# A two-block transformer/SSD kernel: earlier normalisation, three-product scores, a reordered scan step, a halved last tile, and unread TensorE products between the two modulation sums

**Profiler page.** How to read it: one execution, slowest core, us unless ns; L and a number is a source line. 1 busy time by engine, 2 the same in 40 slices (tenths; PEclk the granted TensorE clock), 3 DMA queues, 4 the chain that set the end, 5 groups by cost and what they waited for, 6 DMA issues and landing times.

```text
span 1775.6 us, 21870 instructions
## 1 busy us (share of the span) xinstructions
PE 1704.5 (96%) x7952; PEld 1373.8 (77%) x7952; DVE 723.1 (41%) x1075; ACT 706.6 (40%) x947; POOL 784.7 (44%) x608
## 2 busy tenths in 40 slices
PE   3899998999999999999999999999999999999997
PEld 1677788888888889877777787888887788888885
DVE  5455725111110025577777677776113222222002
ACT  2455535322223344424434544545223433333232
POOL 2333233544446653543444343344444344444663
PEclk7899999999999999999999999999999999999998
DMA  8344311322223323332222232222223222222331
GB/s 328 131 168 152 132 60 52 126 93 91 91 75 89 96 84 119 120 107 95 83 107 96 85 116 84 96 83 86 104 85 142 83 95 95 95 95 69 91 96 63
DMA packets 53104, 184.55 MB, mean 104 GB/s; under 512 B 5904, under 2 KB 6160, under 8 KB 52656
## 3 DMA queue, kind: packets, MB, share of 16 engines
q1 hardware_dynamic: 53040, 183.67, 30.1%
HBM read 179.39 MB, written 4.26 MB: 103 GB/s over the span
## 4 chain that ended last, share of the span: by engine, by line
PE 90%; DVE 6%; ACT 1%; DMA 1%; issue 1%; POOL 0%; SPq 0%; DVEq 0%; ACTq 0%
PE PR L533 26%; PE PR L537 26%; PE PR L534 25%; PE AX L868 2%; PE PR L544 1%; PE PR L546 1%; PE PR L545 1%; DMA cond<-wcond 1%; PE AX L615 1%; PE AX L644 1%; PE AX L872 1%; PE AX L628 1%; DVE macc L1481 1%; DVE st L1801 1%; PE AX L557 1%
## 5 line engine op out<-in xcount | busy, mean ns | idle before, releaser
L468 POOL TENSOR_TENSOR wlo<-raw,whi 128x512 fp32r<-128x512 f32 (+1 forms) x594 | 775.2, 1328 | 932.5 <-ACT whi L952 932.3
L952 ACT ACTIVATE whi<-raw 128x1024 fp32r<-128x1024 f32 x288 | 302.0, 1051 | 169.8 <-PE PR L537 151.1
L533 PE MATMUL PR<-h3h,whi 128*128 128x512 f32 x608 | 245.6, 404 | 0.0
L534 PE MATMUL PR<-h3l,whi 128*128 128x512 f32 x608 | 240.4, 395 | 0.0
L537 PE MATMUL PR<-h3h,wlo 128*128 128x512 f32 x608 | 154.1, 395 | 0.0
L533 PE MATMUL PR<-h4h,whi 128*128 128x512 f32 x352 | 140.5, 399 | 0.0
L534 PE MATMUL PR<-h4l,whi 128*128 128x512 f32 x352 | 139.9, 398 | 0.0
L537 PEld LDWEIGHTS PR<-h3h,wlo 128*128 128x128 f32 x608 | 114.2, 188 | 27.6
L533 PEld LDWEIGHTS PR<-h3h,whi 128*128 128x128 f32 x608 | 114.4, 188 | 26.5 <-issue 1.2
L534 PEld LDWEIGHTS PR<-h3l,whi 128*128 128x128 f32 x608 | 114.4, 188 | 26.3 <-issue 1.0
L534 PE MATMUL PR<-fl,whi 128*128 128x512 f32 x330 | 130.5, 396 | 0.0
(11 more groups left out here) (284 smaller groups left out, 2921.4 us busy)
## 6 DMA issues: line engine op xcount, KB each, us to landing
raw<-w SPq DMA_DIRECT2D x224, 512.0 KB, 3.5
cond<-wcond SPq DMA_DIRECT2D x48, 512.0 KB, 4.7
raw<-w SPq DMA_DIRECT2D x32, 384.0 KB, 3.1
raw<-w SPq DMA_DIRECT2D x32, 320.0 KB, 2.9
abc_a<-acum_rows SPq DMA_DIRECT2D x8, 512.0 KB, 4.1
abc_b<-acum_rows SPq DMA_DIRECT2D x8, 512.0 KB, 4.0
x<-xin SPq DMA_DIRECT2D x1, 2048.0 KB, 8.2
x_keep<-x SPq DMA_DIRECT2D x1, 2048.0 KB, 7.3
```

The lines of the kernel that those rows point to most:

```text
L468: ins = pool.tensor_tensor(wlo[:, j, a:a + n], raw[:, j, a:a + n], whi[:, j, a:a + n], ALU.subtract)
L533: pe.matmul(bank, whi[:, j, w], oh[:, k0 + k, :], start=first and i == 0, stop=False)
L534: pe.matmul(bank, whi[:, j, w], ol[:, k0 + k, :], start=False, stop=False)
L952: act.activation(whi[:, j, :], raw[:, j, :], ACT.Copy).then_inc(hi_ready, 1)
```

**Timings so far.**

| | before |
|---|---|
| median of 3 runs | 1779.57 us |
| profiled execution, its own time | 1777.39 us |
| its span | 1775.6 us |
| TensorE busy | 1704.5 us (96%) |
| VectorE, ScalarE, GpSimd busy | 723.1, 706.6, 784.7 us |
| mean granted TensorE clock, whole span | 0.983 |
| granted clock 0 to 20, 20 to 40, 40 to 60, 60 to 80 us | 1.00, 0.64, 0.51, 1.00 |
| TensorE busy in those stretches | 8.34, 3.33, 14.10, 20.00 us |
| DMA in the first two of them | 334 and 359 GB/s |
| TensorE's last product ends, last store issued | 1762.9, 1773.5 us |
| TensorE busy in 760 to 1320 us (the scan) | 547.89 of 560 us |

**Computes.**

```python
def first_block(x, c, ...):
    mod = silu(c) @ w_cond + b_cond              # 1024 -> 6 * 1024
    shift_m, scale_m, gate_m, shift_f, scale_f, gate_f = split(mod)
    h = rmsnorm(x, g_mix_pre) * (1 + scale_m) + shift_m
    q, k, v, u = split(h @ w_in)                 # 8 heads of 64; u is 512 wide
    attn = stick_breaking_attention(q, k, v)     # z = q.k / 8, strictly causal, sums of log(1 - sigmoid(z))
    mix = concat([attn, pooling_mixer(u, w_pool, pool_scale)]) @ w_out
    x = x + gate_m * rmsnorm(mix, g_mix_post)
    h = rmsnorm(x, g_ffn_pre) * (1 + scale_f) + shift_f
    return x + gate_f * rmsnorm((silu(h @ w_gate) * (h @ w_up)) @ w_down, g_ffn_post)

def second_block(h, ...):
    h = h + hybrid_mixer(rmsnorm(h), ...)        # chunked SSD scan over 32 heads, a short convolution, w_o
    h = h + swiglu(rmsnorm(h), w_gate, w_up, w_down)
    return rmsnorm(h, final_norm_w)
```

**Modification.** Start: the w_cond blocks come in another order, ahead of x, which comes after the first four; two of them (8 and 9) are multiplied by silu(c) on TensorE directly instead of on VectorE; the bias is put into PSUM by a product with the identity; x times the reciprocal norm is made between the last three blocks on VectorE (`norm_x`), so that after the modulation only a scale and a shift are left, which VectorE writes as the high part directly; ScalarE makes the full value and VectorE and GpSimd the low part; the first unit runs its products in the order high x high, low x high, high x low. Between the two column sums, TensorE runs two fp32 products of x into bank 2 of AX (nothing reads them) after each of six steps of VectorE. Attention: q and k are split into high and low parts, the scores are three fp32r products, and VectorE adds the mask to PSUM (`mask`) in place of the constant product. Scan: VectorE's product of decays and scores stands ahead of the last convolution part and the state update. End: the sum for the last feed-forward's norm is moved behind that layer's first unit; the last down tile is done in two halves of 256 tokens, each with its own sum, norm and store.

```diff
+FIRST_COND = (8, 0, 9, 1, 2, 3, 4, 5, 6, 7, 10, 11, 12, 13, 14, 15)
+DIRECT = (8, 9)
...
+            sp.dma_start(vec[:, :], vecs[:, :]).then_inc(s_vec, 16)
+            sp.dma_start(con[:, :], cons[:, :]).then_inc(s_con, 16)
+            for at in range(RING):
+                load_cond(FIRST_COND[at], at)
             sp.dma_start(x[:, :, :], xin[:, :, :]).then_inc(s_x, 16)
-            sp.dma_start(con[:, :], cons[:, :]).then_inc(s_con, 16)
-            sp.dma_start(att[:, :, :], atts[:, :, :]).then_inc(s_con, 16)
-            for n in range(RING):
-                load_cond(n, n)
-            with sp.Fori(0, 2) as i:
-                for j in range(RING):
-                    load_cond(RING * i + (RING + j), j)
+            for at in range(RING, 2 * KT):
+                load_cond(FIRST_COND[at], at % RING)
             def load_in(u):
                 kind, p = QKVU[u]
                 load_unit(u, u % RING, w8_at(4 * int(p) + "qkvu".index(kind)))
-            load_in(0)
-            for n in range(12, 16):
-                load_cond(n, n % RING)
-            for u in range(1, RING):
+            for u in range(RING):
                 load_in(u)
-            sp.dma_start(wp[:, :, :], wpool[:, :, :]).then_inc(s_con, 16)
+            sp.dma_start(att[:, :, :], atts[:, :, :]).then_inc(s_att, 16)
+            sp.dma_start(wp[:, :, :], wpool[:, :, :]).then_inc(s_wp, 16)
...
-            def unit(u, j, oh, ol, k0, n, bank, first=True, last=True, each=None, order=None):
+            def unit(u, j, oh, ol, k0, n, bank, first=True, last=True, each=None, order=None, late=False):
                 pe.wait_ge(hi_ready, u + 1)
-                for i, k in enumerate(order or range(n)):
+                for i, k in enumerate(order or range(n - late)):
                     if each is not None:
                         pe.wait_ge(*each(k))
                     w = slice(k * P, (k + 1) * P)
                     pe.matmul(bank, whi[:, j, w], oh[:, k0 + k, :], start=first and i == 0, stop=False)
                     pe.matmul(bank, whi[:, j, w], ol[:, k0 + k, :], start=False, stop=False)
                 pe.wait_ge(lo_ready, u + 1)
-                for i, k in enumerate(order or range(n)):
+                for i, k in enumerate(order or range(n - late)):
                     mm = pe.matmul(bank, wlo[:, j, k * P:(k + 1) * P], oh[:, k0 + k, :], start=False,
                                    stop=last and i == n - 1)
+                if late:
+                    pe.wait_ge(*each(n - 1))
+                    mm = strip(j, oh, ol, k0, n - 1, bank, slice(0, T), False, last)
                 mm.then_inc(unit_used, 1)
...
+            def mod_first(m):
+                pe.wait_ge(*cond_taken(KT * m + KT - 1))
+                for k in range(KT):
+                    mm = pe.matmul(PR[:, 3, KT * m + k:KT * m + k + 1], macc[:, m, k * P:(k + 1) * P], con_("ones", 0, 1),
+                                   start=False, stop=True, skip_group_check=True)
+                mm.then_inc(msum_done, 1)
+            def mod_direct(n):
+                j, uses = cond_at(n)
+                pe.wait_ge(cond_in[j], 16 * uses)
+                for k in range(KT):
+                    mm = pe.matmul(PR[:, 3, KT + k:KT + k + 1], cond[:, j, k * P:(k + 1) * P], cvec[:, n - KT:n - KT + 1],
+                                   start=False, stop=True, skip_group_check=True)
+                mm.then_inc(direct_used, 1)
+            def first_unit():
+                pe.wait_ge(hi_ready, 1)
+                for k in range(KT):
+                    pe.wait_ge(hh_ready, k + 1)
+                    pe.matmul(PR[:, 0, :], whi[:, 0, k * P:(k + 1) * P], h1h[:, k, :], start=k == 0, stop=False)
+                pe.wait_ge(lo_ready, 1)
+                for k in range(KT):
+                    pe.matmul(PR[:, 0, :], wlo[:, 0, k * P:(k + 1) * P], h1h[:, k, :], start=False, stop=False)
+                for k in range(KT):
+                    pe.wait_ge(*lo_part(0, k))
+                    mm = pe.matmul(PR[:, 0, :], whi[:, 0, k * P:(k + 1) * P], h1l[:, k, :], start=False, stop=k == KT - 1)
+                mm.then_inc(unit_used, 1)
+            pe.wait_ge(s_vec, 16)
+            pe.wait_ge(s_con, 16)
+            pe.matmul(PR[:, 3, 0:16], con_("ident"), vec[:, V["b_cond"]:V["b_cond"] + 16], start=True, stop=True)
+            pe.wait_ge(cvec_ready, 1)
+            mod_direct(8)
+            mod_direct(9)
             sumsq(0)
-            mod_sum(0)
-            mod_sum(1)
+            mod_first(0)
+            for n in range(10, 2 * KT):
+                pe.wait_ge(*cond_taken(n - 1) if n > 10 else cond_taken(7))
+                for k in range(2):
+                    pe.matmul(AX[:, 2, :], con_("ones"), x[:, k, :], start=True, stop=True)
+            mod_first(1)
...
-                pe.wait_ge(qkvu_ready, nth("k", p) + 1)
+                pe.wait_ge(qkl_ready, lows(nth("k", p)))
                 if h == 0:
                     pe.wait_ge(mod_ready, 1)
                     pe.wait_ge(late_ready, 1)
                     if h >= 1:
                         pe.wait_ge(w_ready, 2 * h - 1 + n)
                     for j, c in blocks:
-                        pe.matmul(AXf[:, c:c + T - j * P], kT[r, p % 2, j * P:(j + 1) * P], qT[r, p % 2, j * P:T],
-                                  start=j != 3, stop=False, skip_group_check=True)
-                    for j, c in blocks:
-                        mm = pe.matmul(AXf[:, c:c + P], late[:, 0, :], late[:, 1, :], start=False, stop=False,
-                                       skip_group_check=True)
+                        for i, (ks, qs) in enumerate(((kh, qh), (kh, ql), (kl, qh))):
+                            mm = pe.matmul(AXf[:, c:c + T - j * P], ks[r, p % 2, j * P:(j + 1) * P], qs[r, p % 2, j * P:T],
+                                           start=j != 3 and i == 0, stop=False, skip_group_check=True)
                     mm.then_inc(z_done, 1)
...
-            sum_once(V_WO + KT)
-            gate_up(0, U_GU2, h4h, h4l, lambda k: (hl_ready, HL_WO + k + 1), (gs_ready, R0), (us_ready, R0))
-            down(2, KT // 2, U_DN2, fh2, fl2, (res_ready, RES_WO + KT))
-            sum_once(V_DN2 + KT)
+                         each=(lambda k: (ml_ready, k + 1)) if j == 0 else None, late=j == 0)
+            wait = banks([(gs_ready, R0), (us_ready, R0)] * 2)
+            for j in range(4):
+                wait(0, j)
+                unit(U_GU2 + j, j, h4h, h4l, 0, KT, PR[:, j, :],
+                     each=(lambda k: (hl_ready, HL_WO + k + 1)) if j == 0 else None, late=j == 0)
+                if j == 0:
+                    sum_once(V_WO + KT)
+            gate_up(1, U_GU2, h4h, h4l, None, (gs_ready, R0), (us_ready, R0))
+            down(2, KT // 2 - 1, U_DN2, fh2, fl2, (res_ready, RES_WO + KT))
+            pe.wait_ge(res_ready, RES_WO + KT + KT - 3)
+            for j, (k0, nk) in enumerate(DOWN_K):
+                unit(U_DN2 + 24 + j, j, fh2, fl2, k0, nk, PR[:, 0, :], first=j == 0, last=j == 3)
+            def rest_sum(e):
+                pe.wait_ge(vacc, V_DN2 + KT - 1)
+                pe.matmul(AX[:, e, HALF[e]], con_("ones"), ssum[:, HALF[e]], start=True, stop=False)
+            def last_sum(e):
+                pe.wait_ge(msq_ready, MSQ_DN2 + KT + e)
+                pe.matmul(AX[:, e, HALF[e]], con_("ones"), sq[:, 1, HALF[e]], start=False, stop=True).then_inc(ss_ready, 1)
+            pe.wait_ge(res_ready, RES_WO + KT + KT - 2)
+            for e, c in enumerate(HALF):
+                for j, (k0, nk) in enumerate(DOWN_K):
+                    if e == 0:
+                        pe.wait_ge(hi_ready, U_DN2 + 28 + j + 1)
+                        pe.wait_ge(lo_ready, U_DN2 + 28 + j + 1)
+                    for k in range(nk):
+                        if e == 1 and j == 0 and k == 5:
+                            rest_sum(0)
+                            last_sum(0)
+                        mm = strip(j, fh2, fl2, k0, k, PR[:, 1 + e, :], c, j == 0 and k == 0, j == 3 and k == nk - 1)
+                    if e == 1:
+                        mm.then_inc(unit_used, 1)
+                    if e == 1 and j == 2:
+                        rest_sum(1)
+                if e == 0:
+                    mm.then_inc(half_done, 1)
+            last_sum(1)
...
-            act.wait_ge(s_con, 48)
+            act.wait_ge(s_vec, 16)
             act.activation(cvec[:, :], vec[:, V["c"]:V["c"] + KT], ACT.Silu).then_inc(cvec_ready, 1)
             squares()
-            act.activation(late[:, :, :], att[:, :, :], ACT.Copy).then_inc(late_ready, 1)
-            rms(1, sq_used, 8)
-            for u in range(LEAD):
-                hi(0, 4, u)
-            split_h(ht1, h1h, lambda k: mod[:, k:k + 1])
+            rms(1, sq_used, 8, dst=AX[:, 1, :])
+            hi(0, 4, 0)
+            for k in range(4):
+                full(k)
+            hi(0, 4, 1)
+            for k in range(4, KT):
+                full(k)
+            hi(0, 4, 2)
...
```

(186 more changed lines are left out.)

57 lines of the change are left out of this document (14 added, 43 removed).

**Predicted.** The prediction took TensorE to bound the kernel nearly everywhere (96% busy). Its gains, 13 (start) + 7 (attention) + 8 (scan) + 2.4 (moved sum) + 4.5 (end), made 35 us, so 1745 us, range 1735 to 1757 us.

**Effect.** About level: a run takes 0.49% less time than it did.

The changed kernel took 1771.29 us (median of 6 runs, 1768.44 to 1773.47) against 1779.59 us before (6 runs); the ratio is 0.9951, with a 95% interval of 0.9933 to 0.9968. So it is 0.5% faster, 8 us, where the prediction had 35 us and a range of 1735 to 1757 us. The profiled execution took 1769.67 us, with a span of 1767.9 us.

What follows compares the result with a forecast made beforehand.

Steps and rivals of the forecast that it cites:

- the attention gains 7 us: Attention, eight heads: three fp32r products cut a head's scores from 3.2 to 2.1 us; 9 us, taken as 7 for waits.
- The danger that the forecast named: Attention: mask puts VectorE's queue between scores and ScalarE, 4 us lost per head; with 8 us at start, 1785 us; slower 0.02.
- The start gains 13 us: Start: earlier, shorter second column sum and eight scalings replacing a 12 us chain end the first unit near 47 to 48 us.
- If the unread products hold the clock at 1.00: Start: condition of the 13 us gain, that the unread products keep the clock at 1.00, where it was 0.51.
- The scan gains 8 us: Scan: TensorE waits 12.9 us for the scores' decays; their earlier place should win back about 8 us.
- The moved sum wins 2.4 us: End: moving the sum for the last feed-forward's norm behind that layer's first unit wins 2.4 us.
- The end wins 4.5 us and the halves cost nothing: End: 5.39 us of scaling and the sum before it become half as long, 4.5 us; 256-column products start 0.12 us apart.

**Why the prediction was wrong.**

The forecast was 1745 us, a gain of 35 us, with a range of 1735 to 1757 us; the kernel took 1771.29 us, a gain of 8 us. The main cause is something that the forecast never counted: the change removed the one early load of the table set that holds both the logarithm and the exponential, and ScalarE then loaded a table 40 times between 60 and 320 us, 1.28 us each, where it had loaded one once. With the single line that loads this set early put back, and nothing else altered, the kernel took 1745.84 us: the loads cost 25.5 us.

- **The step that failed: "the attention gains 7 us".** It priced TensorE's work in a head (3.2 us down to 2.1 us) and named VectorE's queue as the risk, and took ScalarE's chain in a head as unchanged. The new call of the first norm passes a destination, and the helper `rms()` loads the common set only where it gets none. The first head's exponentials and logarithms then took 7.4 us from first start to last end, against 3.5 us with the load put back. The stretch from the second unit's start to the first w_out unit took 183.0 us in place of the 164.8 us before the change, and 160.9 us with the load put back; the one from there to the first gate and up units took 88.7 us, 83.3 us before, and 85.6 us with the load put back. So the loads cost 22 us in the first stretch and 3 us in the second. Some of it is half clock: the mean granted clock from 60 to 240 us was 0.93, against 0.98 with the load put back. Even with the load the two stretches together win 1.6 us where the forecast had 7 us. The Trainium skill, "ScalarE: Activation LUTs", section "What ACT_TABLE_LOAD costs", gives about 1283 ns for the load, and the trace agrees (1283 ns). It adds a drain of about 1380 ns to each switch; here an exponential ended at 70.01 us and the logarithm behind the load started at 71.32 us, 1.31 us for the whole switch, and the measurement decides. The Trainium skill, "ScalarE: Activation LUTs", section "Table sets: the hidden batching unit", says that one set holds both functions; with it loaded early, no load stood between them in any head.
- **What the loads cost depends on what stands beside them.** The kernel before the change, with its early load left out, became 11.6 us slower; the changed kernel with the scores and mask as they were lost 14.5 us to the same loads; with the new ones it lost 25.5 us. The new scores take 10 us from TensorE, work that would have covered ScalarE's longer chain, and set the mask ahead of it. That the cost depends on them is measured; how the 11 us divide between the shorter scores and the mask is not.
- **The danger that the forecast named, the mask and the low parts on VectorE, was not the cause.** With the load in place, going back to the old scores and mask made the kernel 1.8 us slower, not faster. The price of the scores on TensorE was right: 9 us forecast, 10.1 us measured over the units beside the heads. But little of it was a gain of the whole: TensorE then waited 2.0 us for VectorE's sums of w_cond and 1.9 us for its pooling.
- **"The start gains 13 us": 5.5 us.** The forecast had the first unit end at about 47.5 us; the second unit's first product started at 54.8 us, and the difference of 7.3 us is made up as follows. The six normalisations of 0.68 us that now stand between the last three blocks kept VectorE busy until the second column sum, so that it began at 39.2 us against 39.6 us before, 0.4 us earlier, where 2 us were forecast. The sum has as many products as before, not half, and took 1.95 us where 1 us was forecast. The eight scalings took 6.1 us in place of 3.2 us. The low parts, to which the forecast gave no time of their own, kept VectorE busy 6.9 us more, 1.22 us each; what is left of the forecast behind the scalings is about 5.6 us (an estimate: 24 products, 0.23 us apart), and it took 7.2 us. The two rows of VectorE (40 to 56 us) and GpSimd's work beside them:
```profile
L1531 DVE TENSOR_TENSOR h1l<-xn,h1h 128x512 fp32r<-128x512 f32 x6 | 6.9, 1219 | 0.0
L1525 DVE TENSOR_SCALAR h1h<-xn,amix,mod 128x512 fp32r<-128x512 f32 x8 | 6.1, 837 | 0.0
```
```profile
43.70 2.74 POOL L507 TENSOR_TENSOR h1l<-xn,h1h 128x512 fp32r<-128x512 f32 x2 [1.92 <-ACT xn L1115]
46.41 9.88 POOL L496 TENSOR_TENSOR wlo<-raw,whi 128x256 fp32r<-128x256 f32 x9
```
The scalings that ran while GpSimd was idle took 0.54 us each, 0.46 us apart; the sixth and the seventh, beside GpSimd, took 1.5 us each. The low parts all ran beside GpSimd. The same form of subtraction later in this kernel, six in 3.69 us with GpSimd idle, shows what they take alone; of the ten behind them, the six that ran beside GpSimd took 1.78 us each:
```profile
1207.91 3.69 DVE L1962 TENSOR_TENSOR yl<-yy,yh 128x512 fp32r<-128x512 f32 x6
...
1218.71 12.72 DVE L1962 TENSOR_TENSOR yl<-yy,yh 128x512 fp32r<-128x512 f32 x10
```
So about 5.6 us of VectorE's time in the start (an estimate: 2.4 us in the scalings, 3.2 us in the low parts) go with GpSimd's work beside it. No run takes that work away, so what it costs the kernel is not shown.
- **"If the unread products hold the clock at 1.00": they held it, for the sum only.** It shrank from 3.57 us to 1.95 us. The clock was 0.50 from 42 to 52 us all the same; TensorE then had gaps of 0.6 to 1.1 us between VectorE's tiles. Without the products the kernel took 1773.04 us, which these runs can't tell from 1771.29 us.
- **"The scan gains 8 us": 17.0 us.** The wait for the decays went almost wholly (TensorE stood idle 12.9 us in the scan before, 0.8 us after), and so did two stretches of half clock: 849 to 857 us and 977 to 985 us had a mean clock of 0.79 before, and none had less than 1.00 after. By that clock the two stretches cost 3.4 us (an estimate: twice 8 us x 0.21). I took back only part of the wait and left the clock out. The remaining 1.5 us is not traced, and no run puts the old order back alone.
- **"The moved sum wins 2.4 us": 3.4 us. "The end wins 4.5 us and the halves cost nothing":** from the end of the last down product to the end of the span it won 4.4 us (12.7 us before, 8.3 us after), but from the first of the last down products to the end of the last the changed kernel took 124.9 us in place of 123.4 us, 1.5 us more, where the halves and their sums lie.

With the load put back, 1745.84 us is close to the 1745 us of the forecast, but partly by chance: the start won 8 us less than forecast and the attention 5 us less, and the scan won 9 us more. By the spans of the profiled executions that kernel won 31 us.

**What to carry to other kernels.**

When a change gives a helper a new argument, read what the helper does with it on every engine, and compare the counts of table loads before and after: a state that one early instruction sets can hold for hundreds of microseconds. A change that shortens the bounding engine's work can make another one's cost dearer, since it takes away work that hid it; price a longer side chain against the cover that the other parts leave. Read the duration of an operation from rows in which the neighbouring engine does what it will do in the new place: here VectorE's took up to 2.8 times as long beside a busy GpSimd. Keeping an engine's clock up to a point is worth only what it does before its next gap.

**What the runs showed of the hardware.**

- A switch of ScalarE's table set took 1.28 us for the load and 1.31 us from one function's end to the next one's start, in every head alike.
- VectorE's operations of 128x512 that read and wrote SBUF alone were slower while GpSimd ran: in the changed kernel the scaling took 0.54 us with GpSimd idle and 1.50 us beside it, and the subtraction for a low part 0.68 us with GpSimd idle, 1.22 us beside its work on 128x256 and 1.78 us beside its work on 128x512. The same kind of operation with an input in PSUM was not: `xn` (x times the reciprocal norm, which lies in PSUM) took 0.68 us both with GpSimd idle (31.9 to 38 us) and beside it (39.1 to 40.3 us), and the 22 products of a unit's sums in PSUM with `rr` in the last gate and up units took 0.69 us each, eleven of them beside a busy GpSimd.
- The granted clock fell from 1.00 to 0.50 at about 42 us in the changed kernel. TensorE had been busy with no gap over 0.1 us from 26.8 us to 41.15 us and then had its first gap, of 1.06 us. It came back to 1.00 about 10 us later, with TensorE busy nearly all the time from 48.2 us on.
